# Layer 2's gate products all placed under the prompt attention, behind the first transpose of each unit

## What was changed

For `per == 1` the list `under_prompt(u)` names one product for an even unit and two for an odd one: 0; 1, 2; 3; 4, 5; ... 22, 23. All 24 products so stand in the prompt attention (before: 16), and `window_samples` has none left (before: 8). In a unit after the first, a product no longer stands ahead of the wait for the normalised scores but behind the first transposes (and the next scores), and an odd unit's second one behind the second transposes; ScalarE's copies move to the same places. GpSimd's stores and weight loads follow. For `per == 2` the lists are as before.

```diff
+    def under_prompt(self, u):
+        if self.per == 2:
+            return [2 * u, 2 * u + 1]
+        return [u + u // 2, u + u // 2 + 1][0:1 + u % 2]
+
+    def done_under_prompt(self):
+        return 1 + max(self.under_prompt(4 * SLOTS - 1))
...
-            for i in range(len(units) - 1):
+            for i in range(gates.run.done_under_prompt() // gates.run.per - 1):
                 gates.store(pool, i)
...
             def weigh(u):
-                if u == 0 or gates.run.per == 1:
-                    gates.project(pe, gates.run.per * u)
+                if u == 0:
+                    gates.project(pe, 0)
                 pe.wait_ge(s.dve_b, u + 1)
                 turn(u, 0)
                 if u % 2 == 0 and u + 2 < len(units):
                     scores(u // 2 + 1)
-                if u and gates.run.per == 2:
-                    gates.project(pe, 2 * u)
+                if u:
+                    gates.project(pe, gates.run.under_prompt(u)[0])
                 turn(u, 1)
-                if gates.run.per == 2:
-                    gates.project(pe, 2 * u + 1)
+                for v in gates.run.under_prompt(u)[1:]:
+                    gates.project(pe, v)
                 turn(u, 2)
...
-                if u == 0 or gates.run.per == 1:
-                    gates.copy(act, gates.run.per * u)
+                if u == 0:
+                    gates.copy(act, 0)
...
                     if q == 0:
-                        if u and gates.run.per == 2:
-                            gates.copy(act, 2 * u)
+                        if u:
+                            gates.copy(act, gates.run.under_prompt(u)[0])
                         if u + 1 < len(units):
                             exps(u + 1)
-                    elif q == 1 and gates.run.per == 2:
-                        gates.copy(act, 2 * u + 1)
+                    elif q == 1:
+                        for v in gates.run.under_prompt(u)[1:]:
+                            gates.copy(act, v)
...
-    first_gate = gates.run.per * 4 * SLOTS
+    first_gate = gates.run.done_under_prompt()
...
-            for i in range(4 * SLOTS - 1, GATE_UNITS - 1):
+            for i in range(first_gate // gates.run.per - 1, GATE_UNITS - 1):
                 gates.store(pool, i)
```

## The computation

```python
h = _rmsnorm(x, norm_mix[l])
qkv_a, z_a, a_a, b_a, qkv_b, u_c, gate_logits = _split_cols(h @ w_in[l])
o_a, ... = _deltanet(...)
o_b, ... = _dilated_branch(qkv_b, ...)      # windowed attention, prompt and samples
o_c, ... = _pool_branch(u_c, ...)
gates = sigmoid(gate_logits).reshape(B, T, 3, D_MODEL)
merged = gates[:, :, 0] * (o_a @ wb0) + gates[:, :, 1] * (o_b @ wb1) + gates[:, :, 2] * (o_c @ wb2)
x = x + merged @ w_out[l]
x = x + _peer(...)                          # expert retrieval
```

## Where the time went without the edit

| | us |
|---|---|
| median of 3 runs | 5082.92 (5079.27 to 5083.6) |
| the profiled execution | 5079.27 |
| its span | 5077.5 |
| PE busy in the span | 4437.2 (87%) |
| DVE busy | 3112.1 (61%) |
| ACT busy | 1204.1 (24%) |
| L1322 PE MATMUL, gate products, x1728 | 460.2 busy, 6.4 idle before |
| mean granted TensorE clock | 0.961 |

### Its profile

The page is one execution under the profiler, slowest core; times in us unless marked ns, Lnnn a source line. Parts: engine busy times, 40 slices in busy tenths (PEclk is TensorE's granted clock), DMA queues, the critical chain, the costliest instruction groups (busy, mean ns, idle before and its releaser), DMA issues. The chain is left out here.

```text
span 5077.5 us, 49040 instructions
## 1 busy us (share of the span) xinstructions
PE 4437.2 (87%) x16640; PEld 2571.4 (51%) x16640; DVE 3112.1 (61%) x7393; ACT 1204.1 (24%) x3019; POOL 1599.0 (31%) x1418
## 2 busy tenths in 40 slices
PE   8899999999989777778999899799999887777765
PEld 6766677755444333334447866676544443222211
DVE  6523323247777799976657524432677678999676
ACT  2211211022222233331112212210222222333211
POOL 0412000015344444443320412100444444444454
PEclk9999999999999999999999999999999999999977
DMA  2223242349999999999980223441899999999998
GB/s 109 84 86 114 72 149 84 118 165 415 418 413 413 410 420 417 411 412 419 419 347 35 94 86 136 174 157 51 349 419 417 411 403 420 420 416 414 419 406 347
DMA packets 254171, 1455.84 MB, mean 287 GB/s; under 512 B 26336, under 2 KB 68064, under 8 KB 101408
## 3 DMA queue, kind: packets, MB, share of 16 engines
q0 software_dynamic: 176608, 1263.35, 61.0%
q1 hardware_dynamic: 73984, 185.77, 10.0%
q10 hardware_dynamic: 3328, 3.58, 0.2%
HBM read 1420.92 MB, written 51.80 MB: 290 GB/s over the span
## 5 line engine op out<-in xcount | busy, mean ns | idle before, releaser
L3000 PE MATMUL ps<-early,diag 128*128 128x512 f32 (+1 forms) x3616 | 1753.8, 632 | 405.0 <-ACT diag L2908 404.1
L2790 POOL DMA_INDIRECT early<-in_peer,ids x980 | 1125.2, 1148 | 1435.7 <-PE ps L3000 1301.5
L2832 DVE SCALAR_TENSOR_TENSOR early<-early,rows 128x1024 f32<-128x1024 f32 x980 | 1185.7, 1223 | 467.1 <-DMA early<-in_peer,ids 464.6
L3000 PEld LDWEIGHTS ps<-early,diag 128*128 128x128 f32 (+1 forms) x3616 | 677.0, 195 | 1406.5 <-issue 722.9
L2908 ACT ACTIVATE diag<-consts_sb,weight 128x128 f32<-128x128 f32 (+1 forms) x1058 | 368.4, 391 | 751.6 <-DVE weight L2844 733.9
L1322 PE MATMUL ps<-hT,gate_ring 128*128 128x288 f32 (+2 forms) x1728 | 460.2, 421 | 6.4 <-ACT gate_out L1334 3.4
L2897 ACT ACTIVATE gel<-dot 128x2 f32<-128x2 f32 x576 | 117.3, 204 | 1172.1 <-DVE early L2832 980.8
L1322 PEld LDWEIGHTS ps<-hT,gate_ring 128*128 128x128 f32 x1728 | 313.6, 191 | 146.8 <-issue 35.7
L3000 PE MATMUL ps<-late,diag 128*128 128x512 f32 (+1 forms) x472 | 243.4, 660 | 80.1 <-ACT diag L2908 79.9
L2930 PE MATMUL ps<-late 128*128 128x320 f32 (+2 forms) x1024 | 251.8, 400 | 0.0
L2930 PEld LDWEIGHTS ps<-late 128*128 128x128 f32 x1024 | 190.1, 190 | 73.9 <-issue 28.7
(11 more groups left out here) (392 smaller groups left out, 5639.4 us busy)
## 6 DMA issues: line engine op xcount, KB each, us to landing
gate_ring<-in_in_gate POOLq DMA_DIRECT2D x48, 512.0 KB, 4.3
slot<-in_w_branch SPq DMA_DIRECT2D x16, 1152.0 KB, 5.2
ring<-in_in_delta SPq DMA_DIRECT2D x8, 2048.0 KB, 8.6
late<-in_peer_query SPq DMA_DIRECT2D x32, 512.0 KB, 7.7
early<-in_peer,ids POOLq DMA_INDIRECT x980, 15.4
slot<-gate_rows SPq DMA_DIRECT2D x16, 864.0 KB, 7.0
slot<-in_in_pool SPq DMA_DIRECT2D x6, 2048.0 KB, 10.8
gate_ring<-in_in_gate SPq DMA_DIRECT2D x24, 512.0 KB, 10.5
```

Source lines behind the costliest of these rows:

```text
L2790: pool.indirect_dma_start(place(q), None, table_rows, bass.IndirectOffsetOnAxis(ap=ids[:, n, c:c + 1], axis=0)).then_inc(s.pair[PLACE[q]], 16)
L2832: nc.vector.scalar_tensor_tensor(out=up, in0=up, scalar=1.0, in1=rows[:, n, :], op0=ALU.mult, op1=ALU.mult, accum_out=dot[:, i % 2, k:k + ...
L3000: ins = nc.tensor.matmul(g.ps[0:r, 2 * (n % 2) + m, :], diag[:, (SUMMED[q] - 1) % DIAGS, 0:r], place(q)[:, D + m * 512:D + (m + 1) * 512], ...
```

## Expected

TensorE was taken as the limit in layer 2's prompt attention (85.8 us busy of 99). +25 - 10 = +15 us, with up to 2 given back, about +13 on 5082.9: 5096 us, 8 times in 10 within 5084 to 5106.

## On the chip

New time over old: 1.0075, so slower.

The changed kernel takes 5122.19 us (5118.92 to 5125.61, 4 runs) against 5083.26 us before (4 runs beside it): a ratio of 1.0075, 95% interval 1.0061 to 1.0088. It is 39 us slower. All twelve executions of the changed kernel on record lie between 5111.99 and 5126.06 us.

A forecast was written before the change was run, and what follows sets the result against it.

The forecast's parts named there:

- the stage would grow by the 23 us of products: Layer 2's prompt attention: eight gate products of 2.87 us, 23.0 us together, move in, and little of them can be hidden.
- the new order would add 1 to 2 us of idle per short pair of units: Layer 2's prompt attention: 1 to 2 us more idle in a short pair, none in a long; stage grows 23 to 27 us.
- a copy ahead of the exponential can delay the next transposes: Layer 2's prompt attention: ScalarE copies the gate product before the next exponential (1.36 us), which the following unit's transposes need.
- the value products' wait that the new order fills: Layer 2's prompt attention: 13 us of idle, mostly before value products waiting up to 2.23 us; the new order fills part.
- the first layer as the model of the new order: Layer 1, built in the new way, shows a wait of 1.32 us at the scores.
- the sample attention would give back 7 to 13 us: Layer 2's sample attention: should shrink by 23 us but cannot, as the cached values' load lies bare; gives back 7 to 13.
- one long wait for the cached values: Layer 2's sample attention: without gates, the load of the second half of the values, some 12 to 15 us, lies bare.
- an issue 4 us earlier: Layer 2's sample attention: without gates, the load of the second half of the cached values is issued about 4 us earlier.
- a product's 2.87 was counted: Layer 2's sample attention: one more gate product, behind the issue of the cached values' second half, goes, saving 2.87 us.
- Eight weight loads were counted as gone: Layer 2's sample attention: transfer lands soon after issue; with 10 us of products swallowed by the prompt stage's idle, 5070 us.
- +25 and -10: Layer 2's prompt attention grows by 25 us and its sample attention gives back 10, together +15 us.
- +13 us: Whole kernel: +15 us less up to 2 us where the load meets fewer gate weights, about +13 us on 5082.9.

## Looking back

### Why the prediction was wrong

The main cause of the 39 us: the prompt attention of layer 2, where TensorE is the limit, grew by 41.2 us (98.5 to 139.7), and the sample attention, which had held eight gate products in its gaps, gave only 5.5 back. The 41.2 are 23.0 of products, 14.5 of new idle time and 3.7 of work at a lower clock. Two parts make the growth, and each costs about the same alone. With 24 instead of 16 products at their old place the stage took 125.4 us (+26.9) and the kernel 5106 us. With 16 products at the new place it took 122.0 us (+23.5) and the kernel 5108 us. With both, 139.7 and 5122; the parts overlap by 9 us, mostly because a second product in an odd unit fills a wait of the value products. With all 24 at the new place and ScalarE's copy moved behind the exponential in even units, the stage took 124.4 us and the kernel 5107.

**That the stage would grow by the 23 us of products: right.** With only the number of products changed the trace shows it: 22.7 us more busy time, and 4.4 us of waits for ScalarE's copy between two products that share a bank.

**That the new order would add 1 to 2 us of idle per short pair of units (those of early tokens, with fewer keys) and none in a long pair, so that the stage grows by 23 to 27 us: the step that failed.** That a copy ahead of the exponential can delay the next transposes was named; its size was far off. Idle time rose from 12.8 us to 27.2, with 16.5 us before nine transposes, up to 2.6 us each and largest in the long pairs, and 7.4 us before seven groups of scores, up to 1.6. ScalarE works in order, and the gate's copy now stands ahead of the next unit's exponential. In an even unit TensorE first does the next pair's scores and then the product, so the copy comes late: the exponential had its input at 3154.8 us and began at 3158.3. The division and the next transposes follow from it. With the exponential put ahead of that copy in even units, and nothing else changed, the waits fell to 4.2 us, the stage to 124.4 us and the kernel by 15 us, to 5107. At the old place the gate product, 2.87 us, stood in just this wait for the division, of which 0.4 us was left to see; the prediction counted the value products' wait that the new order fills (11.2 us to 1.0) as gain and valued what it opens at a fraction. It took the first layer as the model of the new order, where every unit has two products of 4.15 us; there no transpose waits for the division, as TensorE does the second product meanwhile, and in the second layer an even unit has only one.

**That the sample attention would give back 7 to 13 us: too much.** It gave 5.5, and 4.2 of these need no product to leave: with only the order changed and all eight products still there, the stage took 48.6 us, as it had neither the wait of 2.0 us for the cached values nor the 2.1 us of slower work behind it. Against that run, taking the products out gave 1.3 us. Here is the account of the 5.5. TensorE's busy time fell from 45.3 to 29.9, which is 15.4 and not 23.0: the work that stayed took 7.6 us longer. Its idle rose from 7.4 to 17.3 us, and 23.0 - 7.6 - 9.9 = 5.5. The idle was expected as one long wait for the cached values, behind an issue 4 us earlier. In fact the issue came 22.7 us into the stage against 23.0, so 0.3 us earlier, and the wait for the data was 1.85 us against 2.02. From issue to use it was 11.8 us against 15.7, and behind that 12.7 against 14.0, 1.3 us less where a product's 2.87 was counted. (Eight weight loads were counted as gone from this stage; the trace before has six there.) The idle appeared at other places, as 3.18 us for VectorE's preparation of the queries and twice, 3.69 and 3.76 us, for its division. These steps had run under the gate products. The longer work is the clock: granted 0.74 of full speed in this stage, a mean between its two levels of 1.2 and 2.4 GHz, after 0.94 before, and the first 40 small value products of the cache took 2.36 us instead of 1.30. The two terms show together when work is put back: with eight unread products of the same size put back, the clock was 0.97, the idle 5.3 us, and the stage took 48.7 us against 47.3. So for this stage those 23 us of work cost 1.5 us. The Trainium skill, page "TensorE: Matmul & The Clock Gate", section "What's actually happening", says that the gate sets TensorE's rate by how busy it has been; by that rule the trace agrees, 0.74 at 29.9 us busy of 47.3 and 0.97 at 43.4 of 48.7. How much shorter the stage would be if it were sparse and yet at the full clock was not tried.

**The clock in the prompt attention: not in the sum.** Busy time there rose by 3.7 us beyond the products' 23.0, at a granted clock of 0.96: three products took 4.44, 4.40 and 3.78 us instead of 2.77, each after a wait of 2.15 to 2.65 us for the division, with four transposes between. With the exponential put ahead of the copy most of these waits and the 3.7 us were gone, at a clock of 0.99. But with only the order changed the stage had 18.9 us of such waits and the clock was 0.99 as well, with 1.3 us more busy time than before. So the waits alone don't bring the lower clock; what does is open.

**The sum.** Forecast were +25 and -10; the stages moved by +41.2 and -5.5, that is +35.7 of 39. The direction was right, the size a third: +13 us against 39. About 3 us lie outside both stages, in stretches with unchanged instructions; the other edits had 1.5 to 5.4 us there, and where they come from stays open.

### What to carry to other kernels

Filler work is worth what the stage takes without it, not its own duration: 23 us of products cost 1.5 us in the sample attention, where TensorE without them stood waiting for VectorE, and 27 us in the prompt attention, where TensorE sets the pace. Before moving work, list the waits that it covers now at each place; they come back when it leaves. And when a product moves, look at the queue of the engine that reads it: a copy placed in order ahead of the step that the next unit needs holds up that step until the product is done.

### What the runs showed of the hardware

The granted clock of TensorE fell without any long idle stretch. In the prompt attention the waits were at most 2.7 us and the busy share 80% (112.4 of 139.7), yet two products took 4.4 us and one 3.8 instead of 2.77. Neither the last wait nor the busy share of a stage tells it: a product behind an equal wait of 2.15 us took 2.77 us, and with only the order changed the prompt attention was 71% busy (87.0 of 122.0), with waits of up to 2.6 us, at a clock of 0.99. In the sample attention, 63% busy with waits of up to 3.8 us, the mean clock was 0.74. Taking work away from TensorE made its remaining work slower, 29.9 us instead of 22.3, and with unread products in the gaps the clock was back at 0.97.
